# A decoder layer with sparse attention: another order of heads and slots, sample scores ahead of the query norm, and 64-row index products in pairs

### What is the reference?

```python
p = split_proj(rmsnorm(x, norm_in) @ w_in)          # q, k, v, z_attn, q_idx, k_idx, w_idx, h, b, c, z_conv
q = partial_rope(rmsnorm(p["q"].reshape(Bn, T, 8, 128), g_q), pos, 32)
k = partial_rope(rmsnorm(p["k"].reshape(Bn, T, 2, 128), g_k), pos, 32)
qi = partial_rope(p["q_idx"].reshape(Bn, T, 16, 64), pos, 16)      # 16 index heads of 64
ki = partial_rope(rmsnorm(p["k_idx"], g_kidx)[:, :, None, :], pos, 16)[:, :, 0]

def index_scores(qi, wi, ki, q_pos, k_pos):
    dots = jnp.einsum("bthd,bld->bthl", qi, ki)
    s = jnp.einsum("bth,bthl->btl", wi, jax.nn.relu(dots))
    return jnp.where(k_pos[None, None, :] <= q_pos[None, :, None], s, -jnp.inf)

# each query keeps the 256 keys with the highest index scores, then
attn = softmax(q . k_selected / sqrt(128)) . v_selected
# the sample's queries do the same over 16384 cached keys that a page table names
mix = jnp.concatenate([attn * silu(z_attn), b * conv3(c * h) * silu(z_conv)], axis=-1)
return x + mix @ w_out, k, v, ki, new_buf
```

### What does the change do?

Four things. (1) In the query jobs VectorE reads the sample's scores of a job before that job's norm and rotary, instead of after. (2) The items have another order: the heads of position 4 (six of them first) are interleaved with the slots of positions 0, 1 and 2; those of 5, 6 and 7 with the slots of 3, 4 and 5; the slots of 6 and 7 come last. (3) An index product has 64 rows instead of 128 of which 64 were zero: the head pair of one 128-row block is two products with tile_position rows 0 and 64, issued one behind the other, each into its own PSUM bank. (4) An item thus holds heads of two different quads, so the sums are taken for two quads at once, every fourth (or second) item; the Relu buffers are 5 instead of 4, with a wait for the sums. Some buffers move, and GpSimd's loads of output weights 1 and 2 move from position 5 to 6.

```diff
-    for p in range(8):
-        hs = head_items(p + 4) if p + 4 < 8 else []
-        nsp = 2 * TORD[p] + 2
+    for hp, sps in ((4, (0, 1, 2)), (5, (3,)), (6, (4,)), (7, (5,)), (None, (6, 7))):
+        hs = head_items(hp) if hp else []
+        sl = [("slots", p, 2 * n) for p in sps for n in range(2 * TORD[p] + 2)]
         done = 0
+        if hp == 4:
+            ITEMS += hs[:6]
+            hs = hs[6:]
         for j, it in enumerate(hs):
             ITEMS.append(it)
-            while done < (j + 1) * nsp // len(hs):
-                ITEMS.append(("slots", p, 2 * done))
+            while done < (j + 1) * len(sl) // len(hs):
+                ITEMS.append(sl[done])
                 done += 1
...
+    def ends_sums(it):
+        per = 16 // it[2] // 2
+        return it[0] == "heads" and (it[1] % 16 // it[2]) % per == per - 1
+
...
-                if p == 5:
-
-                    g.wait_ge(s_dgm, len(idx_chunks))
+                if p == 6:
+
+                    g.wait_ge(s_hs, 2 * len(idx_chunks))
                     g.wait_ge(s_nb, 3)
                     load_wo(1)
...
-                    for e in range(it[2]):
-                        c4, q = (it[1] % 16 + e) // 4, (it[1] % 16 + e) % 4
-                        ins = pe.matmul(dst[:, e * ncol:(e + 1) * ncol], lhsT=QIT[:, c4 // 2, TORD[p], q, :],
-                                        rhs=KIT[:, c4 % 2, k0:k0 + ncol], start=True, stop=True)
+                    k = it[1] % 16 // it[2]
+                    for x in range(it[2] // 2):
+                        a, q = (k // 4, k % 4) if it[2] == 2 else (k // 2, 2 * (k % 2) + x)
+                        for e in range(2):
+                            ins = pe.matmul(dst[:, 512 * e + x * ncol:512 * e + (x + 1) * ncol], lhsT=QIT[64 * e:64 * e + 64, a, TORD[p], q, :],
+                                            rhs=KIT[64 * e:64 * e + 64, e, k0:k0 + ncol], start=True, stop=True,
+                                            tile_position=(64 * e, 0))
                     ins.then_inc(s_qk, 1)
...
-                    c = it[1] % 16
-                    if it[2] == 4:
-                        quad_sums(n, c // 4, [Rh[ORD[i] % 4][:, q * ncol:(q + 1) * ncol] for q in range(4)])
-                    elif c % 4 == 2:
-                        quad_sums(n, c // 4, [Rh[(ORD[i] - 1 + q // 2) % 4][:, (q % 2) * ncol:(q % 2 + 1) * ncol] for q in range(4)])
+                    if ends_sums(it):
+                        a = it[1] % 16 // 8
+                        for e in range(2):
+                            if it[2] == 2:
+                                cols = [Rh[(ORD[i] - 3 + q) % 5][:, 512 * e:512 * e + 512] for q in range(4)]
+                            else:
+                                cols = [Rh[(ORD[i] - 1 + q // 2) % 5][:, 512 * e + 256 * (q % 2):512 * e + 256 * (q % 2) + 256] for q in range(4)]
+                            quad_sums(n, 2 * a + e, cols)
...
             for m in range(NQ):
-                q_norm(m)
-                if m == 14:
+                if m == 15:
                     sample_queries()
                 for what, j in at_job[m]:
                     sample_dve(what, j)
+                q_norm(m)
...
-                        ac.activation(out=Rh[ORD[i] % 4], in_=PP[i % 2], func=AF.Relu)._wait_ge(s_qk, ORD[i] + 1).then_inc(s_rl, 1)
+                        if ORD[i] >= 5 and SUMS[ORD[i] - 5][1] + 2 >= i:
+                            ac.wait_ge(s_hs, SUMS[ORD[i] - 5][0])
+                        ac.activation(out=Rh[ORD[i] % 5], in_=PP[i % 2], func=AF.Relu)._wait_ge(s_qk, ORD[i] + 1).then_inc(s_rl, 1)
```

More of the change, by code:

```diff
@@ L205, in build_program @@
     CV = R6.sb([128, 8, 128], F32)
-    tA = [R6.sb([128, 512], F32) for _ in range(2)]
-    tB = [R6.sb([128, 512], F32) for _ in range(2)]
+    tA = [R6.sb([128, 384], F32) for _ in range(2)]
+    tB = [R6.sb([128, 384], F32) for _ in range(2)]
     PG = [alloc_at(o_xs + 4096 * j, [128, 2048], BF16) for j in range(4)]
@@ L226, in build_program @@
     sm5 = alloc_at(o_B + 16384 + 2112, [128, 64], F32)
+    R6 = Region(o_tq + 15360)
     Wbc = R6.sb([128, 64], F32)
@@ L231, in build_program @@
     Pm = R6.sb([128, 2, 16], BF16)
-    Zp = R6.sb([128, 2, 32], F32)
-    att = R6.sb([128, 128], F32)
     idx16 = R6.sb([128, 16], I32)
@@ L238, in build_program @@
     Q64 = R6.sb([128, 2, 4, 8, 2], BF16)
+    assert R6.o <= o_tq + 16384
+    R6 = Region(o_tq + 16384)
+    Zp = R6.sb([128, 2, 32], F32)
+    att = R6.sb([128, 128], F32)
     I4 = R6.sb([128, 32], BF16)
     W2 = att.rearrange("p (h x) -> p h x", h=4)
+    Rh4 = R6.sb([128, 1024], BF16)
     R2 = Region()
@@ L261, in build_program @@
     Rh.append(R2.sb([128, 1024], BF16))
+    Rh.append(Rh4)
     IS1 = R2.sb([128, 512], F32)
@@ L395, in build_program @@
     n_tail_items = len(ITEMS)
-    for p in range(8):
-        hs = head_items(p + 4) if p + 4 < 8 else []
-        nsp = 2 * TORD[p] + 2
+    for hp, sps in ((4, (0, 1, 2)), (5, (3,)), (6, (4,)), (7, (5,)), (None, (6, 7))):
+        hs = head_items(hp) if hp else []
+        sl = [("slots", p, 2 * n) for p in sps for n in range(2 * TORD[p] + 2)]
         done = 0
+        if hp == 4:
+            ITEMS += hs[:6]
+            hs = hs[6:]
         for j, it in enumerate(hs):
             ITEMS.append(it)
-            while done < (j + 1) * nsp // len(hs):
-                ITEMS.append(("slots", p, 2 * done))
+            while done < (j + 1) * len(sl) // len(hs):
+                ITEMS.append(sl[done])
                 done += 1
-        while done < nsp:
-            ITEMS.append(("slots", p, 2 * done))
-            done += 1
+        ITEMS += sl[done:]
     n_ahead = 6
@@ L413, in build_program @@
     NHI = sum(1 for it in ITEMS if it[0] == "heads")
+    def ends_sums(it):
+        per = 16 // it[2] // 2
+        return it[0] == "heads" and (it[1] % 16 // it[2]) % per == per - 1
+    SUMS = []
+    for i_, it_ in enumerate(ITEMS):
+        if it_[0] == "heads":
+            SUMS.append(None)
+            if ends_sums(it_):
+                n_s = sum(1 for x_ in ITEMS[:i_] if x_[0] == "heads" and ends_sums(x_))
+                for o_ in range(len(SUMS)):
+                    if SUMS[o_] is None:
+                        SUMS[o_] = (n_s + 1, i_)
     def ends_chunk(it):
@@ L539, in build_program @@
         d_cvo = sem("d_cvo")
-        s_ap, s_dg, s_dgv, s_qk, s_rl, s_dgm, s_cm, s_isev, s_b, s_nb, s_s, s_ex, s_pv, s_ep, s_mul, s_mix, s_tt, s_te, s_wt = [
-            sem("s_" + n) for n in ("ap", "dg", "dgv", "qk", "rl", "dgm", "cm", "isev", "b", "nb", "s", "ex", "pv",
-                                    "ep", "mul", "mix", "tt", "te", "wt")]
+        s_ap, s_dg, s_dgv, s_qk, s_rl, s_cm, s_isev, s_b, s_nb, s_s, s_ex, s_pv, s_ep, s_mul, s_mix, s_tt, s_te, s_wt, s_hs = [
+            sem("s_" + n) for n in ("ap", "dg", "dgv", "qk", "rl", "cm", "isev", "b", "nb", "s", "ex", "pv",
+                                    "ep", "mul", "mix", "tt", "te", "wt", "hs")]
         s_sp, s_ix, s_sd1, s_wb, s_ttr, s_tev, s_sdb, s_sch, s_sia, s_bp, s_bm, s_bc = [
@@ L766, in diag @@
                     g.wait_ge(d_wr, 256)
-                g.wait_ge(s_dgm, chunk_base[p - 1])
+                g.wait_ge(s_hs, 2 * chunk_base[p - 1])
                 g.tensor_tensor(out=Dg[p % 2].rearrange("p (q c) t -> p q c t", q=4),
@@ L806, in _ @@
             for p in range(8):
-                if p + 5 < 8:
-                    diag(p + 5)
-                if p == 5:
-                    g.wait_ge(s_dgm, len(idx_chunks))
+                if p == 0:
+                    diag(5)
+                if p == 3 or p == 4:
+                    diag(p + 3)
+                if p == 6:
+                    g.wait_ge(s_hs, 2 * len(idx_chunks))
                     g.wait_ge(s_nb, 3)
@@ L908, in quad_sums @@
                                     start=c4 == 0, stop=c4 == 3 and not has_mask, tile_position=(0, 32 * q))
-                if c4 == 3:
-                    ins.then_inc(s_dgm, 1)
+                if c4 % 2 == 1:
+                    ins.then_inc(s_hs, 1)
             def fill(i):
@@ L1751, in chunk_act @@
                 else:
-                    ac.wait_ge(s_dgm, n + 1)
+                    ac.wait_ge(s_hs, 2 * (n + 1))
                 ac.activation(out=IS[p][:, k0:k0 + ncol], in_=ps[1][:, 0:ncol], func=AF.Copy).then_inc(s_isev, 1)
```

### What did one profiled run look like?

One profiled execution on the slowest core, in us unless ns is written; L12 is line 12 of the kernel. 1 busy time (PEld: TensorE's weight loads), 2 busy tenths in 40 slices (PEclk: granted clock), 3 DMA queues, 4 the chain that ended last, 5 costly groups with the idle time before them and its releaser, 6 DMA issues.

```text
span 979.4 us, 19296 instructions; the slowest of 8 cores (971.8 to 979.4 us)
## 1 busy us (share of the span) xinstructions
PE 899.8 (92%) x6878; PEld 515.1 (53%) x6878; DVE 529.9 (54%) x1379; ACT 507.1 (52%) x926; POOL 160.5 (16%) x273
## 2 busy tenths in 40 slices
PE   5589999999999999999999999967788999799998
PEld 2355554444457677666765555622234566444444
DVE  3387832268854443345532768697999994011121
ACT  2587842344547997300035555379898887600000
POOL 2046640011111112122000000010111112300000
PEclk9799999999999999999999999999999999899999
DMA  9979339963117769699742222040000006755453
GB/s 213 290 216 204 116 67 153 141 108 66 23 23 130 130 113 157 121 150 163 120 84 46 44 43 44 1 87 1 1 1 2 1 1 107 151 141 160 144 138 111
DMA packets 28734, 98.31 MB, mean 100 GB/s; under 512 B 7257, under 2 KB 9313, under 8 KB 22881
## 3 DMA queue, kind: packets, MB, share of 16 engines
q0 software_dynamic: 9792, 59.05, 36.0%
q1 hardware_dynamic: 18850, 38.02, 13.1%
HBM read 145.22 MB, written 10.81 MB: 159 GB/s over the span
## 4 chain that ended last, share of the span: by engine, by line
PE 72%; ACT 12%; DMA 7%; issue 4%; DVE 4%; POOL 1%; SPq 0%; ACTq 0%; DVEq 0%; POOLq 0%
PE psum L1013 27%; PE psum L1186 12%; PE psum L878 9%; PE psum L926 4%; ACT t L1767 4%; DMA t<-w_kv 3%; PE psum L854 3%; PE psum L940 2%; PE psum L942 2%; DMA t<-xall 2%; PE psum L976 2%; PE psum L907 2%; ACT t L1769 2%; DMA t<-t 1%; PE psum L1084 1%
## 5 line engine op out<-in xcount | busy, mean ns | idle before, releaser
L1013 PE MATMUL psum<-t,t 128*128 128x384 bf16 (+1 forms) x1920 | 301.4, 312 | 0.0
L1013 PEld LDWEIGHTS psum<-t,t 128*128 128x128 bf16 x1920 | 184.0, 98 | 97.9 <-issue 5.2
L1767 ACT ACTIVATE t<-psum 128x1024 bf16<-128x1024 f32 x140 | 138.9, 1029 | 62.0 <-PE psum L926 61.7
L1456 DVE TENSOR_SCALAR_CACHE_REDUCE t<-t,t 128x512 bf16<-128x512 f32 (+6 forms) x98 | 151.4, 1545 | 3.0
L878 PE MATMUL psum<-t,t 128*128 128x512 bf16 x576 | 130.0, 379 | 0.0
L1186 PE MATMUL psum<-t,t 128*128 128x512 bf16 x512 | 113.4, 384 | 0.0
L926 PE MATMUL psum<-t,t 128*128 128x512 bf16 (+1 forms) x304 | 85.8, 373 | 24.5 <-ACT t L1767 15.7
L1620 DVE TENSOR_TENSOR t<-psum,t 128x512 f32<-128x512 f32 (+1 forms) x36 | 22.8, 634 | 133.6 <-PE psum L1186 130.0
L878 PEld LDWEIGHTS psum<-t,t 128*128 128x128 bf16 x576 | 54.5, 98 | 59.7
L854 PE MATMUL psum<-t,t 128*128 128x512 bf16 x272 | 75.8, 398 | 7.6 <-DMA t<-w_kv 7.6
L1186 PEld LDWEIGHTS psum<-t,t 128*128 128x128 bf16 x512 | 50.5, 99 | 61.3 <-issue 3.0
(11 more groups left out here) (211 smaller groups left out, 1142.5 us busy)
## 6 DMA issues: line engine op xcount, KB each, us to landing
t<-w_f POOLq DMA_DIRECT2D x20, 1024.0 KB, 10.3
t<-xall SPq DMA_DIRECT2D x17, 1024.0 KB, 16.9
t<-w_q POOLq DMA_DIRECT2D x4, 2048.0 KB, 17.2
t<-w_out POOLq DMA_DIRECT2D x4, 2048.0 KB, 16.5
t<-xall SPq DMA_DIRECT2D x32, 256.0 KB, 4.6
y_own<-t SPq DMA_DIRECT2D x32, 256.0 KB, 3.2
t<-w_kv POOLq DMA_DIRECT2D x4, 592.0 KB, 22.4
v_own<-t SPq DMA_DIRECT2D x8, 128.0 KB, 4.3
```

Of the source, the lines that this page charges most:

```text
L1013: ins = pe.matmul(ps[bk][:, 0:nn], lhsT=Wf[l % NF][:, kt, sub * 128:(sub + 1) * 128], rhs=xnT_own[:, kt, c0:c0 + nn], start=kt == 0, stop= ...
L1456: chain(v.tensor_scalar(out=jb[:, 0:nk], in0=IS[p][:, 0:nk], scalar1=bis[:, 6:7], scalar2=None, op0=ALU.is_ge, op1=ALU.add, accum_out=bis[ ...
L1767: ac.activation(out=Rh[ORD[i] % 4], in_=PP[i % 2], func=AF.Relu)._wait_ge(s_qk, ORD[i] + 1).then_inc(s_rl, 1)
```

### How long did it take before?

| | |
|---|---|
| time, median of 3 runs | 978.77 us |
| the profiled execution's own time | 980.98 us |
| its span, slowest core (6) | 979.4 us |
| other cores | 971.8 to 978.7 us |
| PE busy over the span | 899.8 us (92%) |
| DVE busy | 529.9 us (54%) |
| ACT busy | 507.1 us (52%) |
| granted TensorE clock, core 6 | 0.978 |
| last searches on DVE, busy in 800:820 and 820:840 | 18.40 and 0.00 of 20 us |
| first output product in the chain | 856.7 us |

### What was predicted before the run?

Each stage had its own bound: TensorE waiting for VectorE in query jobs, TensorE in gates, three engines sharing attention. Output would start at 844 us, not 856.7, so 979 - 13 = 966 us, between 954 and 976.

### Faster or slower?

New time over old: 0.9979, so close to no change.

The changed kernel takes 977.5 us (median of 20 runs; the kernel before 979.56 us over 20 runs). The ratio of the two is 0.9979, with a 95% interval of 0.9971 to 0.9986: faster by 0.2%. The profiled execution has a span of 975.7 us on its slowest core, again core 6 (before: 979.4).

A forecast was written before the change was run, and what follows sets the result against it.

The forecast's parts named there:

- the pairs of 64-row products: Gate and convolution stage: paired products overlap, each item saves about 0.21 us, 54 items, 11 us in all.
- the stretch behind the last mask: End of attention: after the searches and their waits, six slot items and the drain take 15 us; output starts at 844 us.
- Query jobs: Query jobs: reading the sample's scores first fills VectorE's wait for ScalarE's squares; 4 us off 5.3 us in seven waits.
- Block 4's scores: Attention: 14 slot items instead of 2 among block 4's heads make its scores need about 19 us more after attention's start.
- the time of the search: Attention: block 4's search on VectorE begins near 684 us instead of 678.
- attention's start: Gains in the query jobs and the gate and convolution stage let attention start about 15 us earlier.
- About 140 us of searches: Attention: VectorE's searches from the start of block 4's search onward take about 140 us.
- 5 us of waits: Attention: VectorE's searches wait some 5 us for later scores.
- The strongest way to the other side: Attention: pairs don't overlap, TensorE's clock falls, block 4's scores come another 11 us later, slow last slots; about 984 us, no own chance.

### Why was the prediction wrong?

The forecast was 966 us between 954 and 976; measured were 977.5 us. The direction was right and the range too low. The forecast was a chain of terms: attention starts earlier by what the query jobs and the gates stage gain, block 4's search starts later after that, then come the searches, then the last slot items and the drain up to the first output product. Two terms failed most: the pairs of 64-row products, sized at 11 us and worth 1.6, and the stretch behind the last mask, sized at 15 us and 21.2 long. The first was hidden by errors the other way.

**The main cause.** The new order of the items costs what the other parts gain. Alone, in the kernel before, it makes a core's span 10.4 us longer (984.1 us against 973.7), while reading the sample's scores ahead of the query norm, alone, makes it 7 us shorter (966.4). The mechanism: VectorE's searches are a chain of 144 us that can't start before block 4's index scores are there, and the new order puts 14 slot items instead of 2 among that block's heads. In the changed kernel VectorE then idles 26.7 us in one piece, where it had idled 6.3; its chain starts 56.8 us after attention does, not 36.4, and takes 3.9 us more with waits for later scores. That is 24.3 us, against which TensorE's backlog of slots behind the last mask shrinks from 33.6 to 20.9 us, 12.7 us. So attention takes 225.3 us, not 214.3. With the new order alone the same three are 20.5 us later, 2.4 us more and 12.6 us saved, and attention takes 224.3 us: it is the order that does it. Taken out of the changed kernel, though, the order gives back only 3.4 us with the pairs in it and 8.7 without them; why is said at the end of this part.

**Query jobs, 4 us forecast, 7.4 measured on core 6.** The mechanism was right: page products of TensorE waited for a VectorE read that stood behind a norm. The size was read off one row, 5.3 us of idling in seven waits from 200 us on. It left out an eighth wait of 1.9 us ahead of 200 us, and a part of each wait that the row does not show. The products ahead of a wait start at 222.52 us; without a wait the next ones start 0.22 us after such a start, here they start 1.03 us after it. That is a delay of 0.81 us, of which the trace calls 0.64 idle, as the rest lies under the tail of the products before:

```profile
222.52 0.39 PE L1041 MATMUL psum<-t,t 128*128 128x128 bf16 x4
223.55 0.39 PE L1051 MATMUL psum<-t,t 128*128 128x64 bf16 x8 [0.64 <-DVE t L1335]
```

From the first query product to the first gate product core 6 took 148.5 us before and 141.1 after.

**Pairs of 64-row products, 11 us forecast in the gates stage, 1.6 measured: a step that failed.** The step was: two 512-column products overlap and an item saves 0.21 us. They do overlap, 0.39 us for two against 0.59. But a pair stands between 128-row products; the weight load ahead of it had a gap of 0.32 us and the one behind it 0.23, where loads before ran under the products. With 12 gate products between them, items followed each other every 2.38 us both before and after. The Trainium skill, in "TensorEngine Tiling (Array Packing)", section "Key Properties", says that a change of the tiling mode drains the engine. It also says there that different tiles can work in parallel. This trace agrees with both, by the gaps of 0.32 and 0.23 us and by the 0.39 us. The term had taken its rate from four 32-column products side by side without asking what stands around them: in the kernel before their loads had gaps of 0.42 us ahead and 0.23 behind. With the pairs alone put back to 128 rows the stage on core 6 was 356.6 us, against 355.0 with them and 359.4 before. The other 2.8 us, for which the forecast had no term, fit the sums of two quads in a run, eight such products in 0.62 us instead of twice four in 0.40 with gaps around each four; they were not timed alone.

**Block 4's scores 19 us later after attention's start: right, and the time of the search by luck.** It was 20.4 us, and the search began at 684.9 us where 684 had been forecast. But attention started 11.8 us earlier on that core, not 15, and the forecast's own terms do not give 684: it took 678 us for the start of that search in the kernel before, where the row says 676.18, and 678 - 15 + 19 is 682. These two slips, 3.8 us, covered the rest.

**About 140 us of searches and 5 us of waits:** 148.5 us on that core, of which 5.8 are the waits. The same chain took 143.6 us in the kernel before (676.2 to 819.8 us), with no wait for later scores. So the waits were sized well, and the 140 was read 3.6 us short.

**Six slot items and the drain in 15 us: 21.2 measured, the other step that failed.** The last mask came at 833.4 us and output began at 854.6. The six items took 13.3 us, from 833.5 to 846.9, and the gates, transposes and copies behind the last slot 7.7. In the kernel before, with TensorE busy ahead of them, the same six items took 11.4 us (837.27 to 848.68) and the drain 7.8 (to 856.47): 19.2 us that stood in the trace, where 15 were put down. Only some 2 us are new. TensorE had idled 9.27 us for the mask and began at the lower clock: 0.54 to 0.63 us a product up to 837.3 us instead of 0.38, granted clock 0.74 in 820 to 840 us.

**The sum of it on core 6:** attention's start 3.2 us later than forecast (the pairs 9.4 us short, the query jobs 3.4 and the sums 2.8 us better), block 4's scores 1.4, the two slips -3.8, the searches 3.5, the last stretch 6.2. That is 10.5 us: output began at 854.6 us, not 844.

**The strongest way to the other side** was given as 984 us: pairs that do not overlap, so that block 4's scores come 11 us later still, and a last stretch at the lower clock. The pairs do overlap, but were worth little, and the clock did fall after the last mask. But the query jobs' 3.4 us more and the 2.8 us of the gates stage made up for part of it.

**Not foreseen: parts of the change depend on each other.** With the old order the pairs lower the granted clock in attention's first stretch (645 to 675 us of one core) to 0.56 to 0.66, where it is 1.00 with 128-row products, and attention takes 223.0 us instead of 218.5. With the new order the pairs are worth 2 us and the clock of 660 to 680 us is 1.00; there slots lie among the heads, which may be the reason. So with pairs in the kernel the new order costs 3.4 us, without them 8.7 (974.9 against 966.2).

### What carries over to other kernels?

Where one engine's long serial chain sets the end, cost a new order by when the chain's first input comes and what is left behind its last output: here 24.3 us of later masks against 12.7 us of backlog saved. Take the length of a stretch that will not change from its first and last row in the trace before: here 3.6 us of the searches and 4.2 us of the last stretch were missing because less was put down than stood there. Count a product that changes the array's shape with the gaps ahead of it and behind it, and put products of one shape in a run. And when several changes come together, time each alone: one of these was worth 7 us, and the whole 2.

### What did the runs show of the hardware?

- Two 64-row products of 512 columns on rows 0 and 64 run in 0.39 us together (two of 128 rows: 0.59), but between 128-row products the time from one pair to the next did not change, 2.38 us.
- With heads items alone in attention's first stretch (the old order), 64-row pairs in place of 128-row products took TensorE's granted clock down from 1.00 to between 0.56 and 0.66, one core against another, and eight 32-column products then took 1.05 us instead of 0.61. That the smaller work is the reason is argued, not shown.
- After 9.27 us of idling one 128-row product of 512 columns took up to 0.63 us instead of 0.38.
- A wait that the trace shows as 0.64 us of idling held TensorE's next products up by 0.81 us, as part of it lay under the tail of the products before.
